# SiLU of the conditioning behind the first FFN pair, LoRA interpolation by column pairs, gate banks copied by VectorE

### What is the reference?

```python
# block 1, layer 0: attention, then conv_ffn; layer 1: RWKV mixer, then conv_ffn
x = x + moba_attention(rms_norm(x, g), w_qkv, w_o, cos, sin)
x = x + (silu(causal_conv3(h @ w_gate)) * (h @ w_up)) @ w_down
# RWKV: xx = shift(h) - h; each branch has its own mix of h and xx
xw, xa, xg = (h + xx * mu[m] for m in (1, 4, 5))
w = sigmoid(w0 + tanh(xw @ w1) @ w2)     # decay LoRA
a = sigmoid(a0 + (xa @ a1) @ a2)         # key LoRA
g = sigmoid(xg @ g1) @ g2                # gate LoRA
k, r, v = (h + xx * mu[m]) @ w_rkv ...   # three 1024x1024 projections
# block 2: every layer is modulated by the conditioning c
mod = silu(c) @ ada_w[l] + ada_b[l]      # 6 x 1024 columns a layer
```

### What does the change do?

In the FFN, `silu_c` is computed after the first pair's hidden cast, and VectorE waits for it at each row sum instead of at the head. In front of the LoRA stage the norm no longer makes low parts of weights and looks two blocks ahead, not three; those splits are made behind the interpolations. The shifted difference `xx` and the first interpolation are made for two of the eight column tiles at a time, and TensorE waits for each pair of tiles; a third mix buffer takes the third input. The last four LoRA banks (the gate) are copied by VectorE behind the first projection's interpolation. In the attention stage the wait for the constants moves from the head of the loops to their first use.

```diff
@@ -505,21 +505,20 @@
                             ins = nc.vector.tensor_scalar(AT[:, f, :], pb[b][:, i * T:(i + 1) * T], self.gain(f),
                                                           self.bias(f) if self.bias else 0.0, ALU.mult, ALU.add)
                         ins.then_inc(at_ready[b] if self.parts else columns, 1)
-                if self.then is not None:
-                    rest_to(dve, self.then + 1)
-                if self.parts:
-                    for c in range(4):
-                        if self.direct:
-                            dve.wait_ge(at_hi, 4 * self.no + c + 1)
-                            for i in range(2):
-                                f = 2 * c + i
-                                ins = nc.vector.scalar_tensor_tensor(acts[1][:, f, :], pb[c][:, i * T:(i + 1) * T], self.gain(f),
-                                                                     acts[0][:, f, :].bitcast(F32), ALU.mult, ALU.subtract)
-                            ins.then_inc(at_lo, 1)
-                        else:
-                            at_rest(dve, self.no, c)
-                if self.then is not None:
-                    rest_to(dve, self.then + self.look)
+                if not self.parts:
+                    return
+                rest_to(dve, self.then + 1)
+                for c in range(4):
+                    if self.direct:
+                        dve.wait_ge(at_hi, 4 * self.no + c + 1)
+                        for i in range(2):
+                            f = 2 * c + i
+                            ins = nc.vector.scalar_tensor_tensor(acts[1][:, f, :], pb[c][:, i * T:(i + 1) * T], self.gain(f),
+                                                                 acts[0][:, f, :].bitcast(F32), ALU.mult, ALU.subtract)
+                        ins.then_inc(at_lo, 1)
+                    else:
+                        at_rest(dve, self.no, c)
+                rest_to(dve, self.then + self.look)
 
             def pe(self, pe):
                 done = self.normed
@@ -877,7 +876,6 @@
                                                        PT[p % PTS][:, i, probs], start=(half == 0), stop=(half == 1))
                         ins.then_inc(head_out, 1)
 
-                    pe.wait_ge(cst_in, 16)
                     for i in range(12):
                         bank = pb[0 if i % 2 else 7]
                         if 2 <= i < 10:
@@ -890,7 +888,9 @@
                             to_tokens(pe, n0 + i, bank)
                         if 1 <= i <= 8:
                             pe.wait_ge(raw_ready, i)
-                            if i >= 2:
+                            if i == 1:
+                                pe.wait_ge(cst_in, 16)
+                            else:
                                 pe.wait_ge(qk_done, i - 1)
                             nc.tensor.matmul(pb[6][:], const("rot"), raw[:, (i - 1) % 2, :], start=True,
                                              stop=True).then_inc(rot_done, 1)
@@ -1073,7 +1073,6 @@
                         tt(heads[1][:, w, :].rearrange("p f t -> p (f t)"), pb[3][:],
                            heads[0][:, w, :].rearrange("p f t -> p (f t)").bitcast(F32), ALU.subtract).then_inc(at_lo, 1)
 
-                    dve.wait_ge(cst_in, 16)
                     for i in range(12):
                         if i == 4:
                             dve.wait_ge(cst_rest, 16)
@@ -1081,6 +1080,7 @@
                             first_half(i - 4)
                         rest_to(dve, n0 + i + 3)
                         if i == 0:
+                            dve.wait_ge(cst_in, 16)
                             dve.wait_ge(lams_in, 80)
                             products()
                         if 0 <= i - 2 <= 7:
@@ -1219,8 +1219,6 @@
 
                     @block.scalar
                     def _(act):
-                        act.wait_ge(c_in, 16 * (name + 1))
-                        nc.scalar.activation(silu_c[:], silu_c[:], ACT.Silu).then_inc(c_ready, 1)
                         for j in range(pairs):
                             round_to(act, at["gate", j] + 4)
                             act.wait_ge(used, at["gate", j] + 1)
@@ -1245,6 +1243,9 @@
                                 act.wait_ge(used, at["down", j - 2] + 1)
                             h = 2 * (j % 2)
                             nc.scalar.copy(hp[0][:, h:h + 2, :].rearrange("p f t -> p (f t)"), hf[:, j % 2, :]).then_inc(hid_hi, 1)
+                            if j == 0:
+                                act.wait_ge(c_in, 16 * (name + 1))
+                                nc.scalar.activation(silu_c[:], silu_c[:], ACT.Silu).then_inc(c_ready, 1)
                             if j:
                                 round_to(act, min(at["down", j - 1] + 4, last + 2))
                         round_to(act, last + 2)
@@ -1255,7 +1256,6 @@
                         if conv is not None:
                             for b in range(2):
                                 nc.vector.memset(gp[:, b, :, 0:2], 0.0).then_inc(gate_pads, 1)
-                        dve.wait_ge(c_ready, name + 1)
 
                         def convolve(j):
                             dve.wait_ge(gate_copied, hb + j + 1)
@@ -1297,6 +1297,7 @@
                             (l, i), n = places[slot], number[slot]
                             seg, c = i // 4, i % 4
                             k = seg * KT + 2 * c
+                            dve.wait_ge(c_ready, name + 1)
                             dve.wait_ge(ada_in[n % 2], 16 * (n // 2 + 1))
                             for f in range(2):
                                 w = ada[:, n % 2, f * D:(f + 1) * D]
@@ -1353,7 +1354,7 @@
             if conv is not None:
                 conv_before[0] += pairs
 
-        norm = Norm(lambda f: v("norm_mix", KT + f), turns=2, then=first["rkv1"], look=SPLITS, parts=False)
+        norm = Norm(lambda f: v("norm_mix", KT + f), turns=2, then=first["rkv1"], look=2, parts=False)
         ffn(0, ffn_no, first["rkv1"], norm, conv=0)
 
         region.close()
@@ -1372,6 +1373,7 @@
         lora_act = sem("lora_act")
         lora_out = sem("lora_out")
         lora_read = sem("lora_read")
+        gate_read = sem("gate_read")
         rkv_read = sem("rkv_read")
         with ExitStack() as stage:
             xx = xn[:].rearrange("p a b -> p (a b)").rearrange("p (k t) -> p k t", k=KT)
@@ -1379,27 +1381,35 @@
             mix_next = sb("mix_next", [P, 2, KT, T], stage=stage)
             la = sb("la", [P, 3, T], stage=stage)
             within = (slice(0, 64), slice(64, P), slice(0, P))
+            mixed = (mix[:, 0], mix[:, 1], mix_next[:, 1])
             with engine_programs() as block:
                 @block.vector
                 def _(dve):
                     dve.wait_ge(columns, 4)
-                    dve_step.mark(nc.vector.tensor_tensor(xx[:, :, 1:T], AT[:, :, 0:T - 1], AT[:, :, 1:T], ALU.subtract))
-                    dve_step.link(dve, nc.vector.tensor_scalar(xx[:, :, 0:1], AT[:, :, 0:1], -1.0, None, ALU.mult))
-                    for i, m in enumerate((1, 4, 5)):
-                        if i == 2:
-                            dve.wait_ge(lora_first, 1)
+                    for k in range(0, KT, 2):
+                        w = slice(k, k + 2)
+                        dve_step.mark(nc.vector.tensor_tensor(xx[:, w, 1:T], AT[:, w, 0:T - 1], AT[:, w, 1:T], ALU.subtract))
+                        dve_step.link(dve, nc.vector.tensor_scalar(xx[:, w, 0:1], AT[:, w, 0:1], -1.0, None, ALU.mult))
+                        for f in (k, k + 1):
+                            ins = nc.vector.scalar_tensor_tensor(mix[:, 0, f, :], xx[:, f, :], v("rwkv_mu", KT + f),
+                                                                 AT[:, f, :], ALU.mult, ALU.add)
+                        ins.then_inc(mix_ready, 1)
+                    for i, m in ((1, 4), (2, 5)):
                         for k in range(KT):
-                            ins = nc.vector.scalar_tensor_tensor(mix[:, i % 2, k, :], xx[:, k, :], v("rwkv_mu", m * KT + k),
+                            ins = nc.vector.scalar_tensor_tensor(mixed[i][:, k, :], xx[:, k, :], v("rwkv_mu", m * KT + k),
                                                                  AT[:, k, :], ALU.mult, ALU.add)
-                        ins.then_inc(mix_ready, 1)
+                            if k % 2:
+                                ins.then_inc(mix_ready, 1)
+                    rest_to(dve, nk + 1)
 
                 @block.tensor
                 def _(pe):
                     pe.wait_ge(lora_in, 96)
                     for i, w in enumerate((w1, a1, g1)):
-                        pe.wait_ge(mix_ready, i + 1)
                         for k in range(KT):
-                            ins = nc.tensor.matmul(pb[i][within[i], 0:T], w[:, k, :], mix[:, i % 2, k, :],
+                            if k % 2 == 0:
+                                pe.wait_ge(mix_ready, 4 * i + k // 2 + 1)
```

(21 more changed lines are left out.)

### What does the profiler show before the change?

How to read it: one execution, slowest core, us unless ns; L and a number is a source line. 1 busy time by engine, 2 the same in 40 slices (tenths; PEclk the granted TensorE clock), 3 DMA queues, 4 the chain that set the end, 5 groups by cost and what they waited for, 6 DMA issues and landing times. The chain is left out here.

```text
span 2204.8 us, 31528 instructions
## 1 busy us (share of the span) xinstructions
PE 2038.1 (92%) x12420; PEld 1778.7 (81%) x12421; DVE 1732.8 (79%) x1979; ACT 1252.4 (57%) x1262; POOL 49.2 (2%) x87
## 2 busy tenths in 40 slices
PE   6989996996789999889999869999999999999996
PEld 6879995986679988779998758888878888888885
DVE  6748886787568877677787758898889898989886
ACT  5654444441244445654345737777777777777774
POOL 0000000000000000000000000000000000000000
PEclk9999998996699998999999979999999999999998
DMA  6337862201367654268873328898999998989894
GB/s 242 134 144 276 298 247 79 96 2 40 116 227 262 254 191 139 96 238 306 306 286 139 115 77 310 342 361 341 345 340 355 338 364 338 367 331 371 331 368 177
DMA packets 79068, 534.07 MB, mean 242 GB/s; under 512 B 11648, under 2 KB 13056, under 8 KB 15216
## 3 DMA queue, kind: packets, MB, share of 16 engines
q1 hardware_dynamic: 71440, 481.04, 58.4%
q0 software_dynamic: 7376, 51.25, 6.2%
q10 hardware_dynamic: 144, 0.26, 0.0%
HBM read 531.47 MB, written 1.05 MB: 242 GB/s over the span
## 5 line engine op out<-in xcount | busy, mean ns | idle before, releaser
L2576 DVE TENSOR_TENSOR weights_lo<-ring,weights_hi 128x2048 fp32r<-128x2048 f32 x288 | 656.5, 2291 | 97.6 <-ACT weights_hi L2570 95.6
L2570 ACT CAST weights_hi<-ring 128x2048 fp32r<-128x2048 f32 x288 | 550.7, 1916 | 158.3 <-PE bank L2720 69.6
L659 PE MATMUL bank<-acts_hi,weights_hi 128*128 128x256 f32 x1600 | 463.6, 290 | 30.1 <-DVE weights_lo L373 11.9
L373 DVE TENSOR_TENSOR weights_lo<-ring,weights_hi 128x2048 fp32r<-128x2048 f32 x162 | 370.1, 2290 | 142.7 <-ACT weights_hi L365 141.2
L659 PE MATMUL bank<-acts_hi,weights_lo 128*128 128x256 f32 x1600 | 457.0, 286 | 0.0
L659 PE MATMUL bank<-acts_lo,weights_hi 128*128 128x256 f32 x1600 | 456.0, 285 | 0.0
L365 ACT CAST weights_hi<-ring 128x2048 fp32r<-128x2048 f32 x162 | 308.2, 1907 | 236.4 <-PE bank L659 208.2
L659 PEld LDWEIGHTS bank<-acts_hi,weights_hi 128*128 128x128 f32 x1600 | 307.9, 192 | 38.1 <-issue 17.2
L2720 PE MATMUL bank<-weights_hi,xg_hi 128*128 128x512 f32 x768 | 307.8, 401 | 6.2 <-DVE xg_lo L2840 4.2
L659 PEld LDWEIGHTS bank<-acts_lo,weights_hi 128*128 128x128 f32 x1600 | 308.0, 192 | 2.7 <-issue 1.4
L659 PEld LDWEIGHTS bank<-acts_hi,weights_lo 128*128 128x128 f32 x1600 | 307.0, 192 | 0.0
(11 more groups left out here) (436 smaller groups left out, 2657.7 us busy)
## 6 DMA issues: line engine op xcount, KB each, us to landing
ring<-in_experts SPq DMA_DIRECT2D x288, 1024.0 KB, 5.3
ring<-in_dense SPq DMA_DIRECT2D x162, 1024.0 KB, 4.9
ada<-in_ada POOLq DMA_DIRECT2D x48, 1024.0 KB, 5.1
silu_c<-in_c SPq DMA_DIRECT2D x3, 512.0 KB, 5.7
resid<-in_x SPq DMA_DIRECT2D x1, 1024.0 KB, 6.8
out<-resid SPq DMA_DIRECT2D x2, 512.0 KB, 2.6
cst<-in_consts SPq DMA_DIRECT2D x1, 649.5 KB, 8.6
kh<-in_rwkv_g SPq DMA_DIRECT2D x1, 512.0 KB, 7.7
```

What stands on the lines that cost most here:

```text
L373: nc.vector.tensor_tensor(split[1][:, n % SPLITS, :], ring[:, n % RING, :], split[0][:, n % SPLITS, :].bitcast(F32), ALU.subtract).then_in ...
L659: ins = nc.tensor.matmul(bank[:, f * T:(f + 1) * T], split[w][:, m % SPLITS, k * 256 + f * P:k * 256 + (f + 1) * P], acts[x][:, k, :], sta ...
L2570: nc.scalar.copy(split[0][:, (moe_first + j) % SPLITS, :], ring[:, slot, :]).then_inc(hi_ready, 1)
L2576: nc.vector.tensor_tensor(split[1][:, at, :], ring[:, (moe_first + j) % RING, :], split[0][:, at, :].bitcast(F32), ALU.subtract).then_inc( ...
```

### How long did it take before?

| what | us |
|---|---|
| median of 3 runs (2200.1 to 2205.16) | 2203.99 |
| the profiled execution: its own time | 2206.66 |
| its span | 2204.8 |
| TensorE matmuls busy in the span | 2038.1 (92%) |
| TensorE weight loads busy | 1778.7 (81%) |
| VectorE busy | 1732.8 (79%) |
| ScalarE busy | 1252.4 (57%) |

### What happened to the run time?

The kernel now needs 1.1% less time.

The kernel after takes 2179.42 us (median of 4 runs, 2178.16 to 2183.14), the kernel before 2204.57 us (4 runs) beside it: ratio 0.9885, 95% interval 0.9866 to 0.9905, so 25 us less. The profiled execution took 2178.4 us, its span is 2176.5 us.

The account below looks back on a forecast made before the run. The prediction took TensorE to bound the kernel where the change acts. It summed 12.5 + 3 + 7 + 1.5 = 24 us, allowed 2 us for losses, and forecast 2182 us, range 2173 to 2192.

Parts of the forecast that it names:

- The stops of 12.5 us in the FFNs come back whole: Heads of the three dense FFNs: with the SiLU behind the first pair, nearly all 12.5 us of TensorE stops is regained.
- 3 us more by the clock: Behind the FFN stops: about 2 us from a stretch at granted clock 0.63, 3 us with FFN 1's milder form.
- 7 us in the LoRA stage: LoRA stage: pairs of tiles and postponed low parts start the projections near 378 us instead of 385.45, gaining 7 us.
- 1.5 us at the head: Kernel's head: TensorE's 5.4 us wait for the constants is mostly hidden, so moving it gains only 1.5 us.
- 2 us lost again: Allowance of 2 us for gains lost again; the third block's low part now comes after the projections' start.
- the FFN term: Dense FFNs: 12.5 us of stops plus 3 us of low clock regained.
- The rival: VectorE, nearly full in the projections, carries copies and low parts; FFN stops move on: 2210 us; slower by over 0.2%: 0.02.

### Why was the prediction right?

The forecast was 2182 us (2173 to 2192), the measurement 2179.42 us. The main cause is the place of one instruction in ScalarE's order. At the head of each dense FFN the SiLU of the conditioning waited for its DMA, 9.58 us in FFN 0, and the cast of the next weight block stood behind it, so VectorE could not make the block's low part and TensorE stopped. Moving the SiLU and its waits alone, in the kernel before, took off 13.7 us of 2206.16 (ratio 0.9942, 0.9921 to 0.9962); moving only VectorE's wait took off nothing (1.0005, 0.9993 to 1.0016), with 11.6 us of stops left; all the rest of the change, the LoRA stage and the head, without the SiLU's move took off 8.2 us (0.9956, 0.9939 to 0.9972).

Point by point, with stage lengths from one profile of each kernel; the FFN gain was put too low, and the other terms came out near:

- *The stops of 12.5 us in the FFNs come back whole.* Right: no such wait is left in the FFNs, and none moved to the next pair of hidden columns, where ScalarE waits only for TensorE to free a split buffer.
- *3 us more by the clock.* Too small. The FFNs became 9.5, 6.2 and 2.7 us shorter, 18.4 in sum, so 5.9 us beside the stops; with the SiLU and its waits moved alone it was 17.6, so 5.1 us. In FFN 0 before, TensorE ran at a granted clock of 0.50, 1.2 GHz, from the end of its 5.53 us stop at 164.99 us to about 170.3 us, with some 25 matmuls 0.21 us apart, and in the six us from 170 us on at 0.96; where 1.00 was granted they are 0.12 us apart, so this cost about 2.4 us (an estimate from these spacings). The forecast read about 2 us off a window that began 1 us into the slow stretch. In FFN 1 six us behind the stop held 40 matmuls instead of 53, about 1.5 us more, and behind FFN 2's stop of 2.6 us no slow stretch shows (53 matmuls in six us). That makes 3.9 us. The remaining 1 to 2 us were not isolated; FFN 0 alone varies by 1.4 us between kernels in which its code is the same. The TensorE page of the Trainium skill ("TensorE: Matmul & The Clock Gate", "What's actually happening") says that the throttled state is the default and that activity releases it. The trace agrees: 0.50 behind the 5.53 us stop, 0.96 in the six us after that.
- *7 us in the LoRA stage, with the projections starting near 378 us on the clock of the kernel before.* Right: from the norm's columns (ScalarE's first write of the normed activations) to the projections it is 29.9 us against 36.7, 6.8 less, which is 378.7 us on that clock. The steps came out as well. The first product starts 4.0 us behind the columns (about 3.2 forecast) and the three small products end at 16.7 (about 17.2). ScalarE's eight sigmoid banks end 24.2 us behind the columns, 373 us on that clock; the forecast's 8 us off their end at 380.9 us make 373 too, though it wrote 374. VectorE then stood behind its copies and a low part of weights, as forecast. The edits were not priced one by one. At the projections' start the hand-over by pairs of tiles gives 2.5 us and postponing the low parts 2.2 us, while the gate copies on VectorE cost 1.1 us, each found by undoing it alone in the kernel after; the rest of the 6.8 us is not assigned. At FFN 1's head, the first residual add behind the RWKV mixer, pairs give 5.5 us, postponing 0.5 us, and the copies cost 0.9 us. The differences arise behind the projections' start and go with the granted clock: in their first 10 us 63 matmuls against 72 with the full width back, 86 against 72 with the low parts back in front.
- *1.5 us at the head.* 1.9 us here, and 1.0 to 2.0 us in the five kernels with this edit, so near; the 5.4 us wait for the constants gave way to a 3.0 us wait for activations and, later, a 3.3 us wait for a low part of weights. It was not run alone.
- *2 us lost again.* Near in size, but elsewhere. From the projections' start to FFN 1's head, where the forecast suspected the third weight block's low part, nothing is lost: 227.2 us after, 227.3 before. The second mixer of block 2 became 1.4 us longer (119.16 to 120.60), and 2.0 with the SiLU and its waits moved alone. It stayed at 119.3 us with only VectorE's wait moved and at 119.1 with everything but the SiLU's move, so the loss goes with the SiLU's move. About 1 us of it falls in the stretch from 10 to 20 us of the mixer, with 55 matmuls after (51 with the SiLU and its waits alone) against 64 before; why is open.

In sum the stages give 18.4 + 6.8 + 1.9 - 1.4 = 25.7 us, close to the 25 us of the medians, where the forecast had 15.5 + 7 + 1.5 - 2 = 22. The miss is the FFN term.

The rival, that the stops only move to the next pair while VectorE, full in the projections, becomes the slower path (2210 us), did not come true: no stop moved, and the 227.2 us against 227.3 leave nothing for VectorE to have cost there. Only ahead of the projections is VectorE's load felt, by the 1.1 us of the copies.

### What carries over to other kernels?

ScalarE took its instructions in the order of its program here: the cast began at 160.66 us, as the SiLU that waited for its DMA ended. So a small side task that waits for a DMA should stand behind the main work that could run in the meantime; look at what stands behind the wait, not at the wait. The DMA page of the Trainium skill ("DMA: Bandwidth & Descriptors", "Rules for kernel authors") says to wait late on a transfer that was issued early. The trace agrees: the wait moved by one FFN pair, the SiLU found its data present, and the 9.58 us wait was gone. Where a stage starts with one engine feeding another, hand over in pieces: by pairs of tiles the next stage started 2.5 us sooner. Moving copies to an idle engine can cost: on VectorE, with a low part of weights placed between them, they made it start 1.1 us later. Count a stop of TensorE with its tail at the low clock: 5.5 us of stop and about 2.4 us of tail in FFN 0.

### What did the runs show of the hardware that was not expected?

- The tail of a stop differs from stop to stop. Behind 5.53 us of idle TensorE in FFN 0 about 5.3 us ran at half clock, which cost about 2.4 us; behind 4.0 us in FFN 1 six us held 40 matmuls instead of 53, about 1.5 us; behind 2.6 us in FFN 2 six us held 53, nothing.
- A stop of 3.15 us ahead of the projections went with 72 matmuls in the next 10 us (clock 0.83) in the kernel after, and with 63 (clock 0.71) when the stage worked at full width and the products before it came 2.5 us later. One of 1.48 us, with the low parts back in front, went with 86 (clock 1.00). One of 2.01 us went with 72 (0.83) in the kernel before and with 86 (1.00) with the gate copies back on ScalarE: the same stop does not always cost the same.
